# A two-layer encoder on eight cores: stages of the hand-written order divided, and the convolution's taps moved from a buffer in SBUF to PSUM

### What does this kernel compute?

```python
def causal_conv(u, hist, w):
    T = u.shape[1]
    up = jnp.concatenate([hist.astype(u.dtype), u], axis=1)
    y = up[:, 0:T] * w[0]
    for j in range(1, CONV_W):          # CONV_W = 4
        y = y + up[:, j:j + T] * w[j]
    return jax.nn.silu(y), up[:, -(CONV_W - 1):]

def ab_layer(h, ...):
    z = rms_norm(h, norm_g) @ w_in
    a_q, a_k, a_v, a_g, b_qkv, b_g, b_beta, b_alpha = split_cols(z, AB_WIDTHS)
    q = rms_norm(a_q.reshape(Bn, T, A_HEADS, A_HEAD_DIM), q_norm)
    k = rms_norm(a_k.reshape(Bn, T, A_KV_HEADS, A_HEAD_DIM), k_norm)
    ...                                 # window attention with sinks
    c, new_hist = causal_conv(b_qkv, conv_hist, conv_w)
    bq, bk, bv = jnp.split(c, 3, axis=-1)
    ...                                 # delta rule in blocks, output norm, gates
    y = h + jnp.concatenate([o_a, o_b], axis=-1) @ w_out
    return y, (new_k, new_v, s_new, new_hist)
```

### What does the change do?

1. **The convolution's input stays in PSUM.** The transposed input of a pair lies in one buffer `XT[u % 2]` of 3 + 256 columns; its first 3 columns are the last 3 of the pair before, copied by POOL (`HA(u)`). `PC(u, c, b)` is now one block of 128 channels of the pair: 8 matmuls of 259 columns into a bank of its own. ACT's copy of lines 1044 to 1046 is gone for the prompt, ACT's first product and DVE's three taps read the bank, and the bank is free only after the third tap (`free[b] = (dve_tap, ...)`; before: after ACT's copy). `PC` needs both tiles of its pair. POOL's `HO` remains for the sample alone; in the last unit ACT copies the 3 last columns of each block out.
2. **Steps divided where another engine answers.** DVE's `PK` is divided into `PK` (the sum) and `PN` (what comes after POOL's power); DVE's `MX` into `MX`, `MY`, `MZ`, `MW`, `MV` (with PE's `MX` and `MY`, POOL's `MZ`); ACT's `E1` into `E1` and `EN`.
3. **The loads at the start.** `par` is issued first, `cf` last but one and counted with the loads that `MX` waits for.
4. **All five lists are written anew.**

```diff
-PQ.4:7 DG.1.1:5 PK.4:4 SK.3:3 SO:1 AS.3.1.1:5 AC.2:0 PQ.5:3 DK.1.0:16 G.3.0:5 DK.1.1:74 PK.5:1 AT.4:6 AV.3.1:7 L1.1:4 LR.1.2:6
+AS.2.1.1:1 NB.5:4 PC.2.1.1:7 PC.2.1.2:5 DY2.1:4 PC.2.1.3:1 DV.1:4 DG.1.0:7 NB.6:5 DG.1.1:7 PQ.5:1 PC.2.2.0:7 AT.3:5 PC.2.2.1:4
+DK.1.0:07 PC.2.2.2:4 AV.2.1:0 AC.1:7 PC.2.2.3:5 PC.3.0.0:0 DK.1.1:45 PC.3.0.1:0 L1.1:4 PC.3.0.2:5 PK.5:0 LR.1.2:4 LX.1.2:54
...
             def PC(u, c, j):
-                b, = home["PC", u, c, j]; t = tiles(u)[j]
-                e.wait_ge(dve_xT0, t + 1)
+                b, = home["PC", u, c, j]
+                e.wait_ge(dve_xT0, tiles(u)[-1] + 1)
...
+                for k in range(8):
+                    i = e.matmul(bank[b][:, 0:259], lhsT=W0("c%d" % c)[:, k, j * 128:(j + 1) * 128], rhs=XT[u % 2][:, k, :], start=(k == 0), stop=(k == 7))
+                i.then_inc(pe_c)
+                free[b] = (dve_tap, 3 * n_cv(u, c, j))
...
@@ ACT
             def CA(u, c, b):
...
+                bk, = home["PC", u, c, b]
+                e.wait_ge(pe_c, n_pc(u, c, b))
+                if u == NU - 1:
+                    e.activation(out=uhist[:, 4 * c + b, :], in_=bank[bk][:, 256:259], func=AF.Copy).then_inc(act_u)
+                e.activation(out=yv[k % 3], in_=bank[bk][:, 3:259], func=AF.Copy, scale=w).then_inc(act_tap)
...
+            def EN(q):
+                NT = size(put(q))
                 e.wait_ge(pool_rst1, 2 * q + 2)
                 e.activation(out=xn1[q % 2][0:NT, :], in_=hb[q % 3][0:NT, :], func=AF.Copy, scale=rst0[0:NT, q % 2:q % 2 + 1]).then_inc(act_xn1)
...
@@ DVE
             def NB(t):
...
-                if t > 2:
-                    e.wait_ge(pe_g, n_g(t - 3, 1))
...
+                if u > 1:
+                    e.wait_ge(pe_g, n_g(tiles(u - 2)[-1], 1))
+                if u > 2:
+                    e.wait_ge(pool_ha, u - 2)
...
-                        e.scalar_tensor_tensor(out=yv[k % 3], in0=ubP(n)[:, b, j:j + 256], scalar=w, in1=yv[k % 3], op0=ALU.mult, op1=ALU.add).then_inc(dve_tap)
+                        e.scalar_tensor_tensor(out=yv[k % 3], in0=bank[bk][:, j:j + 256], scalar=w, in1=yv[k % 3], op0=ALU.mult, op1=ALU.add).then_inc(dve_tap)
...
             def PK(t):
...
                 e.tensor_reduce(out=r, in_=sqq[0:NT], axis=AX.X, op=ALU.add).then_inc(dve_r10)
+
+            def PN(t):
+                bq, = home["PQ", t]; bk, = home["PK", t]; NT = size(t); r = r10[0:NT, t % 2, :]
                 e.wait_ge(pool_r10, t + 1)
...
@@ POOL
+            def HA(u):
+                e.wait_ge(dve_xT0, tiles(u - 1)[-1] + 1)
+                if u > 2:
+                    e.wait_ge(pe_c, n_pc(u - 2, 2, 3))
+                e.tensor_copy(out=XT[u % 2][:, :, 0:3], in_=XT[(u - 1) % 2][:, :, 256:259]).then_inc(pool_ha)
...
@@ SP
+            e.dma_start(out=par[:], in_=par_d).then_inc(ld_par, 16)
             x_in(0)
-            e.dma_start(out=par[:], in_=par_d).then_inc(ld_par, 16)
-            e.dma_start(out=cf[:], in_=cf_d).then_inc(ld_par, 16)
...
+            e.dma_start(out=cf[:], in_=cf_d).then_inc(ld_sf, 16)
```

More of the change, by code:

```diff
@@ L58 @@
[L58 to L61, removed]
@@ L494, in ubS, with xT0 @@
         def ubS(c):
-            return ub[c % 2][:, 0:4 * 4 * 19].rearrange("p (b s l) -> p b s l", b=4, s=4)
-        def ubP(n):
-            return ub[n % 2].rearrange("p (b l) -> p b l", b=4)
+            return ub[c].rearrange("p (b s l) -> p b s l", b=4, s=4)
+        def xT0(t):
+            return XT[unit(t) % 2][:, :, 3 + 128 * ti(t):3 + 128 * ti(t) + size(t)]
         def seq(a):
@@ L601, in PC @@
             def PC(u, c, j):
-                b, = home["PC", u, c, j]; t = tiles(u)[j]
-                e.wait_ge(dve_xT0, t + 1)
+                b, = home["PC", u, c, j]
+                e.wait_ge(dve_xT0, tiles(u)[-1] + 1)
                 if u == 0:
                     e.wait_ge(ld_w["c%d" % c], 16)
+                    take(b)
+                    chan(b, W0("c%d" % c), xT0(0), 64).then_inc(pe_c)
+                    free[b] = (act_u, c + 1)
+                    return
+                if u == 1:
+                    e.wait_ge(pool_set, 12)
+                else:
+                    e.wait_ge(pool_ha, u - 1)
                 take(b)
-                chan(b, W0("c%d" % c), xTA[t % 3], size(t)).then_inc(pe_c)
-                free[b] = (act_u, n_pc(u, c, j))
+                for k in range(8):
+                    i = e.matmul(bank[b][:, 0:259], lhsT=W0("c%d" % c)[:, k, j * 128:(j + 1) * 128], rhs=XT[u % 2][:, k, :], start=(k == 0), stop=(k == 7))
+                i.then_inc(pe_c)
+                free[b] = (dve_tap, 3 * n_cv(u, c, j))
             def PQ(t):
@@ L1735, in WL @@
                     if part < 3:
-                        e.wait_ge(pe_c, n_pc(NU - 1, part, 1))
+                        e.wait_ge(pe_c, n_pc(NU - 1, part, 3))
                     else:
@@ L1826, in HO, with UH @@
             def HO(u, c):
[L1827 to L1832 removed]
+                if c == 2:
+                    e.wait_ge(pool_hin, 6)
+                    e.dma_start(out=sbc, in_=hnew[:].rearrange("p c s r -> p (c s r)")).then_inc(st_conv, 16)
+            def UH(u):
+                e.wait_ge(act_u, 15)
+                e.dma_start(out=pbc, in_=uhist[:].rearrange("p c r -> p (c r)")).then_inc(st_conv, 16)
             def CB(u, c, b):
```

466 lines of the change are left out of this document (230 added, 236 removed).

### What does the profiler show before the change?

The page is one execution under the profiler, slowest core; times in us unless marked ns, Lnnn a source line. Parts: engine busy times, 40 slices in busy tenths (PEclk is TensorE's granted clock), DMA queues, the critical chain, the costliest instruction groups (busy, mean ns, idle before and its releaser), DMA issues.

```text
span 946.6 us, 27531 instructions; the slowest of 8 cores (935.1 to 946.6 us)
## 1 busy us (share of the span) xinstructions
PE 725.8 (77%) x9299; PEld 530.6 (56%) x9379; DVE 595.2 (63%) x1336; ACT 560.2 (59%) x1155; POOL 199.6 (21%) x294
## 2 busy tenths in 40 slices
PE   1257658778478579698669884389899999999986
PEld 0236446467466457477447674257566666567553
DVE  0055757576886866878968788237548466646443
ACT  1236756488677766678747764178567657545331
POOL 5012125402033011420231123014203204101000
PEclk9997777799779798799979976589999999999999
DMA  9972013622021221142122458831224243232411
GB/s 161 196 127 71 27 34 97 134 77 88 24 71 39 84 69 40 47 130 76 45 72 93 113 108 149 180 119 64 96 70 136 78 140 107 97 118 102 134 60 45
DMA packets 39838, 87.95 MB, mean 93 GB/s; under 512 B 7503, under 2 KB 12879, under 8 KB 37910
## 3 DMA queue, kind: packets, MB, share of 16 engines
q1 hardware_dynamic: 35222, 68.01, 22.3%
q0 software_dynamic: 4480, 18.18, 12.0%
HBM read 75.31 MB, written 29.04 MB: 110 GB/s over the span
## 4 chain that ended last, share of the span: by engine, by line
PE 47%; DVE 14%; DMA 13%; issue 12%; ACT 8%; POOL 3%; DVEq 1%; ACTq 0%; SPq 0%; POOLq 0%
PE psb L593 16%; PE psb L598 12%; DVE t_EA L1300 6%; PE psb L929 4%; DMA t_Woab<-sf 3%; DMA t_EA<-hd 3%; DMA rd<-t_EA 2%; DMA yp<-t_EA 2%; POOL t_r L1629 1%; PE psb L664 1%; DMA t_cf<-cf 1%; PE psb L994 1%; DVE t_EA L1308 1%; DMA t_EA<-xp 1%; PE psb L778 1%
## 5 line engine op out<-in xcount | busy, mean ns | idle before, releaser
L593 PE MATMUL psb<-t_EA,t_Wab 128*128 128x128 bf16 (+1 forms) x3808 | 243.7, 227 | 18.0 <-DVE t_EA L1287 6.7
L593 PEld LDWEIGHTS psb<-t_EA,t_Wab 128*128 128x128 bf16 x3808 | 230.9, 103 | 28.7 <-issue 23.2
L598 PE MATMUL psb<-t_Wab,t_EA 128*128 128x512 bf16 (+3 forms) x781 | 178.6, 376 | 18.3 <-DVE t_EA L1287 6.5
L1300 DVE SCALAR_TENSOR_TENSOR t_EA<-t_EA,t_par 128x256 f32<-128x256 f32 x288 | 146.3, 518 | 37.6 <-ACT t_EA L1057 16.0
L598 PEld LDWEIGHTS psb<-t_Wab,t_EA 128*128 128x128 bf16 (+1 forms) x816 | 78.2, 102 | 93.2 <-issue 29.9
L1105 ACT ACTIVATE t_EA<-psb,t_negM 128x512 bf16<-128x512 f32 (+2 forms) x72 | 45.4, 653 | 18.6 <-PE psb L664 18.4
L1064 ACT ACTIVATE t_EA<-t_EA 128x256 f32<-128x256 f32 (+1 forms) x108 | 42.0, 393 | 23.9 <-DVE t_EA L1300 14.4
L1057 ACT ACTIVATE t_EA<-t_EA,t_par 128x256 f32<-128x256 f32 x96 | 44.6, 502 | 14.4 <-DVE t_EA L1308 10.4
L1046 ACT ACTIVATE t_EA<-psb 128x512 f32<-128x512 f32 x48 | 28.5, 593 | 38.6 <-PE psb L593 36.2
L1629 POOL TENSOR_TENSOR t_r<-t_r,t_half 128x10 f32<-128x10 f32 (+1 forms) x17 | 33.4, 1962 | 67.1 <-DVE t_r L1315 67.1
L1567 DVE SCALAR_TENSOR_TENSOR t_EA<-psb,t_scale_h,t_EA 128x128 bf16<-128x128 f32 (+1 forms) x136 | 37.0, 339 | 16.2 <-PE psb L994 15.7
(11 more groups left out here) (270 smaller groups left out, 1489.4 us busy)
## 6 DMA issues: line engine op xcount, KB each, us to landing
...
```

Of the source, the lines that this page charges most:

```text
L593: i = e.matmul(bank[b][:, c * NT:(c + 1) * NT], lhsT=W[:, k, c * 128:(c + 1) * 128], rhs=xT[:, k, 0:NT], start=(k == 0), stop=(k == 7))
L598: i = e.matmul(bank[b][0:NT, 0:n], lhsT=xT[:, k, 0:NT], rhs=W[:, k, 0:n], start=(k == 0), stop=(k == 7))
L1300: e.scalar_tensor_tensor(out=yv[k % 3], in0=ubP(n)[:, b, j:j + 256], scalar=w, in1=yv[k % 3], op0=ALU.mult, op1=ALU.add).then_inc(dve_tap)
```

### How long did it take before?

| | |
|---|---|
| median of the runs | 951.27 us (3 runs: 949.74, 951.27, 971.51) |
| the profiled execution's own time | 948.45 us |
| its span on the slowest core (core 2) | 946.6 us |
| spans of the eight cores | 935.1 to 946.6 us |
| mean granted TensorE clock | 0.884 to 0.901 |
| busy on core 2 | PE 725.8, PEld 530.6, DVE 595.2, ACT 560.2, POOL 199.6 us |

### What did the forecast say?

Transfers bound it to 53 us and from 575 to 612, engines waiting on each other in layer 0, PE afterwards. 948.45 - 13.8 - 5.8 - 1.0 + 4 + 1.7 - 8.5 = 925.0 us; range 896 to 949.

### Did it help?

The kernel now needs 3.6% less time.

Median 916.49 us (913.20 to 920.50, four runs). Against undisturbed runs of the kernel before on the same chip the ratio is 0.9644, 95% interval 0.9576 to 0.9712: 3.6% faster. The profiled execution took 917.04 us, 31.4 us less than the profiled one before (948.45). The prediction said 925, 23.4 us less.

What follows compares the result with a forecast made beforehand.

Steps and rivals of the forecast that it cites:

- PK divided: Layer 0, DVE: POOL's power no longer holds DVE's list; -13.8 us, the chain's share of 41.5 us of waits.
- Rival 1: All of DVE's 41.5 us wait comes back and the gap before layer 1 closes: 889 us; chance 0.20.
- ACT's copy: Layer 0, ACT: 48 conv bank copies go; -5.8 us on the chain and -1.0 us of hand-overs.
- PE's matmuls: Conv on PE: 259-column matmuls replace two steps of 128 columns; 1 us less over 24 groups, priced at nothing.
- Taps out of PSUM: Conv taps on DVE: reading PSUM costs nothing, mean stays at 518 ns; bounds 484 and 530 ns.
- The banks: Conv banks held until DVE's third tap make PE wait: +4 us; sign, conv matmuls' waits on taps under 10 us.
- The start: First steps: NB.2 at about 50.9, -1.9 us, but PC.1.0's first half leaves the loads' shadow, +3.6; together +1.7 us.
- The transition: Layer 0 to layer 1: rd's last store meets less of the weights, shortening PE's gap; -8.5 us, bounds 0 and -17.
- EN: Layer 1, ACT: no longer waits in its list for POOL's power, but PE is 92% busy and covers it; nothing.

Runs made afterwards that it cites:

- b3: Kernel before with DVE's PK divided, PN left where PK stood and the sum moved up (15 of 17 tiles): 949.10 us, ratio 0.9976.
- a5: Changed kernel with PK put back directly ahead of PN for 12 of 17 tiles, PN keeping its place: 945.88 us, ratio 0.9946.
- a3: Changed kernel with 84 copies put back on ACT, one ahead of each conv block's first product from pair 2 on: 922.70 us, ratio 0.9700.
- a4: Changed kernel with 84 more tap-like instructions on DVE, one ahead of each conv block's taps from pair 2 on: 946.09 us, ratio 0.9960.
- t4: Changed kernel with POOL's loads of wgrp and woc alone moved behind step E1.0: 902.32 us, ratio 0.9497.
- a6: Changed kernel with MY, MZ, MW directly behind MX on DVE and E1 directly ahead of EN on ACT: 925.81 us, ratio 0.9740.

### Why was the prediction right, and where it was not?

The time lies in the range and in the forecast's own range (912 to 938), 8.5 us under the forecast. That it came so near is partly luck: two large steps missed in opposite directions, layer 0 by 16.7 us and the transition by 8.5, and they cancelled in part.

*PK divided, -13.8: mis-sized.* With the copy, the banks and the start the sum gave layer 0 -14.9 us; PE's idle time there fell by 31.6. The sum priced the waits by their place on the chain of the old lists, a third of 41.5 us. In those lists the chain was a fair guide (b3: 2.0 us off the chain, 2.3 gained), but the change replaced the lists, and in the new ones a wait put back lies almost whole on the chain and costs more than its length (a5: 29.4 us for 25.2). Rival 1's price was nearer for this term, though not its time: the gap it closed stayed open. What else in the new lists gave the rest of the 31.6, or took back a part of the 41.5, no run took apart.

*ACT's copy, -6.8: right as far as shown.* ACT's busy time fell by 25.4 us (predicted 25 to 33), and a3's 6.2 us for 32.3 is of that size, though rough.

*PE's matmuls, nothing: 5 us off.* 1,536 matmuls of 128 columns less took L593's 243.7 us down to 136.7 at L596, 107.0 less; the new line has 112.3.

*Taps out of PSUM: right that the place costs nothing, wrong that the mean stays.* The median stayed (484 and 483 ns). The mean went to 481 ns, just outside the 484 to 530 given, as the few long taps beside POOL's work are gone; the prediction had them in its lower bound (34 ns for POOL's traffic) and at nothing in the sum. That is 10.0 us of DVE's time (146.3 to 136.3), 6 to 7 us at a4's rate. The extra 65 ns that the Trainium skill ("VectorE: DVE Perf Modes", the TRN2 errata section) asks of a PSUM source did not appear: in a4's one execution the medians are 483 ns with one input in PSUM and 475 with none. The measurement decides.

*The banks, +4: open, and the sign was looked for in one place only.* The conv matmuls waited 3.2 us for taps, and with 45.2 us more on DVE (a4) 5.1. But most users of a conv bank are other steps: PE's waits for taps are 19.4 us in all, against 4.9 for ACT's copy before. How much of these 14.5 us set the time no run shows.

*The start, +1.7: its signs came.* `NB.2` at 51.01 (about 50.9), and behind it the first two blocks of `PC.1.0`, 3.60 us long, for the half that had run in the shadow of the loads. The time it cost was not measured by itself.

*The transition, -8.5: failed.* The step reasoned that `rd`'s last store stands earlier and so meets less of the weights. It does, and the gap is the same. The prediction followed one transfer through the weights and did not ask which other would be behind them in the new list: `O.3` to `O.5`, with their stores of `hd` and loads of `t_hx`, now stand in front of layer 1's first load. The transfer that the moved steps issue, 256 KB behind 2.5 MB of weights, took 22.73 us, about the 22.9 that the earlier trace rows show for the store of `rd`, which was of one size with it and stood behind the same weights. t4, where it takes 5.36 us, shows that the weights were the cause.

*EN, nothing: right in the sum, wrong in its reason.* PE's wait at layer 1's transposes is 10.1 us, before 8.3 (25.3 us less the gap of 16.96). But a6 shows that PE's work does not cover such waits: with the square and the scaling joined at `EN`'s place, PE waits 14.3 us more at the transposes and layer 1 takes 6.7 us longer.

*Missing:* the three output steps put off behind layer 1's start. They move 6.2 us of PE's work and add none, so they change where the time stands and not the sum.
